# Gates of the experts in DRAM, regrouped by four expert tiles: 2.5 KB pieces for the loads, 512-byte pieces for the stores

## The chip, the core and the metric

The kernel runs on one core of one Trainium2 chip. The metric is the time on the device, in microseconds (us), of one execution of the whole program. All data are 32-bit floats.

## What is computed

The reference is one decoder layer over 1,024 tokens of width 1,024. A mixing layer (spatial gating and differential attention) comes first. After it stands the part that matters here, an expert layer (PEER) with 128 x 128 = 16,384 experts, each one row of two tables:

```
def peer(h, w_query, sub_keys, expert_u, expert_v):
    q = (hf @ w_query).reshape(T, PEER_HEADS, 2, PEER_HALF)
    scores = jnp.einsum('thcd,hcnd->thcn', q, sub_keys)
    s1, i1 = lax.top_k(scores[:, :, 0], PEER_TOPK)
    s2, i2 = lax.top_k(scores[:, :, 1], PEER_TOPK)
    ...
    top_s, pos = lax.top_k(cand_s, PEER_TOPK)
    gates = jax.nn.softmax(top_s, axis=-1)
    ...
        u = expert_u[idx_b]
        act = jax.nn.gelu(jnp.einsum('thkd,td->thk', u, x_b))
        vv = expert_v[idx_b]
        return jnp.einsum('thk,thkd->td', g_b * act, vv)
```

Each token picks 16 experts in each of 8 heads. The output is the sum of the picked rows of `expert_v`, weighted by gate times gelu of the product with the row of `expert_u`.

## The kernel before

The kernel splits the 8 tiles of 128 tokens in two. For the first 3 tiles (`NG`) it fetches the picked rows: GpSimd issues an indirect DMA of 128 rows of 4 KB for each pick (`Rows.fetch`, L94, 6 buffers), and VectorE multiplies and adds them (`Rows.use`, L112 and L117). For the other 5 tiles (`ND`, 640 tokens, `TD`) it computes all experts densely. The experts lie in 128 expert tiles (`ETILES`) of 128.

**The stage of the up product** is in `route_and_up`, one slot for each expert tile `e`. In a slot

- SyncE loads the weight columns of a later tile (512 KB, L241);
- ScalarE rounds them to the matmul's format (`col_hi`, L286) and VectorE takes the rest (`col_lo`, L481);
- TensorE makes the product of a tile with 640 tokens in three passes (L389) into one of two PSUM buffers;
- ScalarE applies gelu to it (L373) and stores it in DRAM as `expert_act` (L343, 320 KB), from one of two buffers.

Between these the slots 20 to 99 also make the gates. The dense gate table has a value for each of 128 x 128 experts and each token. Per group `g` of 8 tokens (`GT`) ScalarE computes one factor (L328, L332, `second_gates`), VectorE the other (L586, the comparison in `first_hots`), TensorE multiplies them (L436), and ScalarE copies the product into `g_buf` (L316, `gates_copy`). Four groups make a block of 32 tokens (`GBLK`); `g_buf` then holds, on each of 128 partitions, 128 expert tiles x 32 tokens, 16 KB. ScalarE issues its store of 2 MB to DRAM (`gates_out`, L339), 20 of them in all. `g_buf` is one buffer, so the first copy of the next block waits until the store has landed:

```
                elif g % 4 == 0:
                    act.wait_ge(g_stored, 16 * (g // 4))
```

The order of ScalarE in the slot with the last copy of a block is: round the columns, issue the store of the last gelu result, copy of a gate group, `second_gates`, issue of the gate store, gelu. An issue of a DMA is an instruction on the queue of ScalarE like every other.

**The stage of the down product** is `down_and_finish`. It runs over 32 groups (`NGROUP`) of four expert tiles (`GROUP`). For each tile SyncE loads the gelu result (L701, 320 KB), the rows of `expert_v` (L703, 512 KB), and a quarter of the gates of the next group (L693, 320 KB, 5 token blocks x 4 tiles x 32 tokens). Gate buffers are `g_raw` and `h_rows_then_gates`; those of results and rows are two each, both in `stage`. VectorE multiplies result and gate (L841), takes the low part of `v` (L845) and of the product (L849); ScalarE rounds the high parts (L741, L743); TensorE sums 4 tiles into the output for 640 tokens (L774, 120 matmuls a group). Two token tiles don't stay in PSUM and are added by VectorE (L828). Between these VectorE uses fetched rows (L117), spread by a fixed schedule. The loads for the tile after next wait for `coef_lo` and `vlo_done`, when VectorE is through with the buffers. The first group's four gate loads are issued back to back in the up stage (L270).

In DRAM the gates lie as `(block, partition, expert tile, token)`: a store writes 16 KB in one piece for each partition, a load reads pieces of 4 tiles x 32 tokens, 512 bytes.

Of the kernel before, what the change touches and what calls it, by code (L numbers as in the profile page):

```python
# [30 lines left out]
P = 128  # L31
# [9 lines left out]
ETILES = NKEY  # L41
# [3 lines left out]
GBLK = 32  # L45
# [5 lines left out]
TD = ND * P  # L51
# [104 lines left out]
def loop(nc, eng, start, end):  # L156

    return nc.Fori(start, end, engines=[eng.engine], hint_back_edge=True)


def route_and_up(nc, h_hi, h_lo, stage, columns, ident, cols, keys_t, v_cols, v_in, a_in, g_raw, g_in, scores, act_d, gate_d, rows):
# [5 lines left out]
    with ExitStack() as ctx:  # L167
# [9 lines left out]
        g_buf = sb("g_buf", [P, ETILES, GBLK])  # L177
# [41 lines left out]
        g_done, g_copied, g_stored = sem("g_done"), sem("g_copied"), sem("g_stored")  # L219
# [5 lines left out]
        def isint(x):  # L225
            return isinstance(x, int)
# [4 lines left out]
        @block.sync  # L231
        def _(sp):

            sp.dma_start(raw[:, 0], cols[2]).then_inc(raw_in[0], 16)
            sp.dma_start(keys, keys_t).then_inc(keys_in, 16)

            def load_ahead(n, b):

                sp.wait_ge(lo_done, n + 2)
                nxt = cols[n + 3] if isint(n) else cols[bass.ds(n + 3, 1)].rearrange("o p c n -> (o p) c n")  # L240
                sp.dma_start(raw[:, 1 - b], nxt).then_inc(raw_in[1 - b], 16)  # L241

            with loop(nc, sp, 0, HEADS) as u:
                load_ahead(2 * u, 0)
                for c in range(2):
                    sp.wait_ge(sc_copied, 2 * u + c + 1)
                    dst = scores[NG:, bass.ds(u, 1), :, c, :].rearrange("a h t n -> t (a h) n")
                    sp.dma_start(dst, sc_out[:, c, NG:]).then_inc(sc_stored[c], 16)
                load_ahead(2 * u + 1, 1)
            for c in range(2):  # L250
                sp.wait_ge(sc_stored[c], 16 * HEADS)

            def next_scores(i):

                if i >= 2:
                    sp.wait_ge(head_read, NG * HEADS + i - 1)
                sp.dma_start(sc_in[:, i % 2], heads[NG * HEADS + i]).then_inc(sc_loaded[i % 2], 16)

            next_scores(0)
            next_scores(1)  # L260
            for e in range(ETILES):
                if e + NQ + 3 <= last_n:
                    load_ahead(e + NQ, e % 2)
                if e % 2 and e // 2 + 2 < ND * HEADS:
                    next_scores(e // 2 + 2)
                g = e - LAG - 1
                if g == GROUPS + 4:
                    sp.wait_ge(g_stored, 16 * (GROUPS // 4))
                    for part in gate_parts(gate_d, 0):
                        sp.dma_start(g_raw[0][:, part[0]].rearrange("p b j t -> p b (j t)"), part[1]).then_inc(g_in[0], 16)  # L270

            sp.wait_ge(lo_done, NQ + ETILES)
            for b in range(2):
                sp.dma_start(stage[:, (2 + b) * D:(3 + b) * D], v_cols[b]).then_inc(v_in[b], 16)

            for b in range(2):
                sp.wait_ge(res_out[b], 16 * ETILES // 2)
            for b in range(2):
                sp.dma_start(stage[:, b * TD:b * TD + TD], act_d[b]).then_inc(a_in[b], 16)

        @block.scalar
        def _(act):
# [53 lines left out]
            def gates_out(blk):  # L336

                act.wait_ge(g_copied, 4 * blk + 4)
                act.dma_start(gate_d[blk], g_buf[:]).then_inc(g_stored, 16)  # L339

            def act_out(e):
                act.wait_ge(res_done, e + NQ + 1)
# [3 lines left out]
            for e in range(ETILES):  # L346
                n, b = e + NQ, e % 2
                if n + 1 <= last_n:
                    next_hi(n, b, n // 2)
                if e:  # L350
                    act_out(e - 1)
                if e == 2:
                    act.wait_ge(tile_routed, 1)
                    nc.scalar.activation(rows.gate[:], rows.gate[:], ACT.Exp).then_inc(exp_done, 1)
                r = e // 16 - 1
                if e % 16 == 0 and 0 <= r < ND:
                    act.wait_ge(tile_routed, r + 2)
                    nc.scalar.activation(expd[:].rearrange("p h k -> p (h k)"), shifted[:], ACT.Exp).then_inc(exp_done, 1)
                if e == gelu_at:
                    rows.gelu(act, nc)  # L360
                copied, made = e - LAG - 1, e - LAG + 1
                if 0 <= copied < GROUPS and copied % 4:
                    gates_copy(copied)
                if 0 <= made < GROUPS:
                    second_gates(made)
                if 0 <= copied < GROUPS and copied % 4 == 0:
                    gates_copy(copied)
                if 0 <= e - LAG - 1 < GROUPS and (e - LAG - 1) % 4 == 3:
                    gates_out((e - LAG - 1) // 4)
                act.wait_ge(up_done, n + 1)  # L370
                if e >= 2:
                    act.wait_ge(res_out[b], 16 * (e // 2))
                nc.scalar.activation(res[:, b, 0:TD].rearrange("p (a t) -> p a t", a=2), ps_up[:, b, :, 0:HD],  # L373
                                     ACT.Gelu_apprx_tanh).then_inc(res_done, 1)
# [252 lines left out]
GROUP = 4  # L627
NGROUP = ETILES // GROUP


def gate_parts(gate_d, m):


    n = TD // GBLK // GROUP
    for i in range(GROUP):
        b = slice(n * i, n * i + n)
        yield b, gate_d[b, :, bass.ds(GROUP * m, GROUP), :].rearrange("b p j t -> p b (j t)")


def down_and_finish(nc, stage, act_d, gate_d, v_cols, v_in, a_in, g_raw, g_in, x_mid, gain, out, rows):  # L640
# [5 lines left out]
    with ExitStack() as ctx:  # L646
# [38 lines left out]
        @block.sync  # L685
        def _(sp):
            def gates_in(m, p, j):


                if j == 0 and not (isinstance(m, int) and m < 1):  # L690
                    sp.wait_ge(coef, GROUP * m)
                b, src = list(gate_parts(gate_d, m + 1))[j]
                sp.dma_start(g_raw[1 - p][:, b].rearrange("p b j t -> p b (j t)"), src).then_inc(g_in[1 - p], 16)  # L693

            def load(m, j):
                e = GROUP * m + j
                b = j % 2
                if isinstance(m, int) and m == 0 and j < 2:
                    return
                sp.wait_ge(coef_lo, e - 1)  # L700
                sp.dma_start(a_raw[:, b], act_d[bass.ds(e, 1)].rearrange("o p t -> (o p) t")).then_inc(a_in[b], 16)  # L701
                sp.wait_ge(vlo_done, e - 1)
                sp.dma_start(v_raw[:, b], v_cols[bass.ds(e, 1)].rearrange("o p d -> (o p) d")).then_inc(v_in[b], 16)  # L703

            def group(m, p, last=False):
                for j in range(GROUP):
                    load(m, j)
                    if not last:
                        gates_in(m, p, j)

            sp.wait_ge(rows.consumed, Rows.U_STEPS)
            group(0, 0)
            group(1, 1)
            with loop(nc, sp, 1, NGROUP // 2 - 1) as w:
                group(2 * w, 0)
                group(2 * w + 1, 1)
            group(NGROUP - 2, 0)
            group(NGROUP - 1, 1, last=True)

            for i, t in enumerate(final):  # L720
                if i >= 2:
                    sp.wait_ge(out_ready, i - 1)
                else:
                    sp.wait_ge(coef_lo, ETILES)
                sp.dma_start(x_rows[:, i % 2], x_mid[t * P:t * P + P]).then_inc(x_in[i % 2], 16)
                if i >= 1:
                    sp.wait_ge(out_ready, i)
                    sp.dma_start(out[final[i - 1] * P:final[i - 1] * P + P], result(final[i - 1])).then_inc(stored, 16)
            sp.wait_ge(out_ready, TT)
            sp.dma_start(out[final[-1] * P:final[-1] * P + P], result(final[-1])).then_inc(stored, 16)  # L730
            sp.wait_ge(stored, 16 * TT)
# [1255 lines left out]
def build(nc, t, scratch="Internal"):  # L1987

    dram = lambda n, s: nc.dram_tensor(n, s, F32, kind=scratch).ap()
# [1 line left out]
    tbl = dram("distance_rows", (HEADS_A, P, RLEN))  # L1991
    scores = dram("scores", (TT, HEADS, P, 2, NKEY))
    act_d = dram("expert_act", (ETILES, P, TD))
    gate_d = dram("expert_gate", (TD // GBLK, P, ETILES, GBLK))
    with ExitStack() as ctx:
        sb = lambda n, s, d=F32: ctx.enter_context(nc.sbuf_tensor(n, s, d))
        v_in = [ctx.enter_context(nc.semaphore(n)) for n in ("v_in0", "v_in1")]
# [3 lines left out]
        with ExitStack() as inner:  # L2001
# [24 lines left out]
            g_raw = [g[:, 0:g_size].rearrange("p (b j t) -> p b j t", j=GROUP, t=GBLK) for g in (g_first, h_rows_gates)]  # L2026
            g_in = [ctx.enter_context(nc.semaphore(n)) for n in ("g_in0", "g_in1")]
# [16 lines left out]
```

## Time and profile before

| | |
|---|---|
| time, median of 3 runs | 2998.75 us (2998.01 to 3003.87) |
| the profiled execution: its own time | 3005.83 us |
| its span on the core | 3004.1 us |
| busy: TensorE, VectorE, ScalarE, GpSimd | 2764.7, 2385.3, 1268.5, 1098.4 us |
| DMA: packets, bytes, mean rate | 309134, 794.26 MB, 264 GB/s |
| first to last issue of a gate store (L339) | 1131.3 to 1835.9 us |
| first to last gate load of the down stage (L693) | 2048.9 to 2925.6 us |

The table is read as follows: the span is the time from the first to the last instruction of one profiled execution. Busy times lie beside each other, so a stage is read from its own windows, not from the sum. A DMA queue is named by its number: q0 carries the row fetches of GpSimd, q1 the transfers that SyncE issues, q10 those that ScalarE issues. The share of a queue is the time that its packets took, over 16 engines' span.

### The profile page before, as it was taken

How to read it: one execution, taken by the hardware profiler on the slowest of the kernel's cores; microseconds unless marked ns; L12 is line 12 of the kernel's file. 1: busy time of each engine (PE TensorE's matmuls, PEld its weight loads, DVE VectorE, ACT ScalarE, POOL GpSimd, SP SyncE). 2: the span in 40 equal slices, each digit the busy share in tenths (PEclk: the TensorE clock that was granted, in tenths of full speed). 3: DMA queues.
4: the chain of work that ended last, by engine and by line, in shares of the span. 5: the costliest groups of instructions: out<-in, count | busy, mean ns of one | idle time of the engine just before them, and what ended most of it. 6: DMA issues, size and time to landing. Idle time of an engine off the chain costs nothing. (4 is left out here: it accounts for less than half of the span.)

```text
span 3004.1 us, 42916 instructions
## 1 busy us (share of the span) xinstructions
PE 2764.7 (92%) x15167; PEld 2418.1 (80%) x15167; DVE 2385.3 (79%) x4150; ACT 1268.5 (42%) x2390; POOL 1098.4 (37%) x779
## 2 busy tenths in 40 slices
PE   7999699887997999999999999997999999999998
PEld 4779466666786999999999999995777778777786
DVE  3612466545989899999999886777999999999998
ACT  4111255422122169898989894222222222222222
POOL 0000000001112444444444565663555555555552
PEclk8999677899998999999999999998999999999999
DMA  7710000313344778888888999999999999999997
GB/s 266 259 70 0 31 0 0 113 63 122 109 131 156 248 255 303 285 307 290 301 291 296 346 390 387 374 361 332 376 383 376 389 389 384 379 388 389 385 383 269
DMA packets 309134, 794.26 MB, mean 264 GB/s; under 512 B 26592, under 2 KB 125568, under 8 KB 304896
## 3 DMA queue, kind: packets, MB, share of 16 engines
q0 software_dynamic: 110592, 402.70, 37.1%
q1 hardware_dynamic: 175936, 301.73, 28.2%
q10 hardware_dynamic: 22464, 88.09, 7.2%
q8 instruction: 70, 1.15, 0.1%
q14 instruction: 72, 0.59, 0.1%
HBM read 694.11 MB, written 98.30 MB: 264 GB/s over the span
## 5 line engine op out<-in xcount | busy, mean ns | idle before, releaser
L94 POOL DMA_INDIRECT fetched<-u_rows,row_index x384 | 579.6, 1509 | 755.6 <-DVE row_act L112 640.1
L94 POOL DMA_INDIRECT fetched<-v_cols,row_index x384 | 514.9, 1341 | 411.7 <-DVE row_sum L117 365.8
L389 PE MATMUL ps_up<-h_hi,col_hi 128*128 128x320 f32 (+1 forms) x2288 | 560.2, 325 | 75.8 <-DVE col_lo L481 47.6
L389 PE MATMUL ps_up<-h_hi,col_lo 128*128 128x320 f32 (+1 forms) x2288 | 551.2, 321 | 3.4 <-issue 3.4
L389 PE MATMUL ps_up<-h_lo,col_hi 128*128 128x320 f32 (+1 forms) x2288 | 551.1, 321 | 0.3 <-issue 0.3
L112 DVE CUSTOM_DVE_ANT_0 fetched<-fetched,h_rows_then_gates 128x1024 f32<-128x1024 f32 x384 | 470.2, 1224 | 78.5 <-DMA fetched<-u_rows,row_index 29.9
L117 DVE SCALAR_TENSOR_TENSOR row_sum<-fetched,row_act,row_sum 128x1024 f32<-128x1024 f32 x381 | 487.3, 1279 | 1.1
L389 PEld LDWEIGHTS ps_up<-h_hi,col_hi 128*128 128x128 f32 x2288 | 391.0, 191 | 91.4 <-issue 72.8
L774 PE MATMUL ps_y<-v_hi,coef_hi 128*128 128x512 f32 x1280 | 403.5, 397 | 65.1 <-DVE coef_lo L849 62.0
L741 ACT ACTIVATE v_hi<-stage 128x1024 fp32r<-128x1024 f32 x128 | 135.9, 1062 | 652.2 <-DMA stage<-v_cols 652.2
L389 PEld LDWEIGHTS ps_up<-h_hi,col_lo 128*128 128x128 f32 x2288 | 393.6, 191 | 14.9 <-issue 3.7
L389 PEld LDWEIGHTS ps_up<-h_lo,col_hi 128*128 128x128 f32 x2288 | 393.9, 191 | 11.6 <-issue 0.4
L774 PE MATMUL ps_y<-v_lo,coef_hi 128*128 128x512 f32 x1280 | 399.5, 394 | 0.0
L774 PE MATMUL ps_y<-v_hi,coef_lo 128*128 128x512 f32 x1280 | 398.6, 393 | 0.0
L774 PEld LDWEIGHTS ps_y<-v_hi,coef_hi 128*128 128x128 f32 x1280 | 241.8, 191 | 125.3 <-issue 58.2
L774 PEld LDWEIGHTS ps_y<-v_lo,coef_hi 128*128 128x128 f32 x1280 | 244.3, 191 | 51.8
L774 PEld LDWEIGHTS ps_y<-v_hi,coef_lo 128*128 128x128 f32 x1280 | 243.2, 190 | 51.5
L332 ACT ACTIVATE second_gate<-key_distance,gate_t,minus_gate_t 128x128 f32<-128x128 f32 x640 | 255.7, 482 | 2.7
L481 DVE TENSOR_TENSOR col_lo<-stage,col_hi 128x1024 fp32r<-128x1024 f32 x142 | 173.6, 1222 | 70.4 <-ACT col_hi L286 55.6
L373 ACT ACTIVATE stage<-ps_up 128x640 f32<-128x640 f32 x128 | 89.7, 700 | 304.6 <-PE ps_up L389 282.1
L328 ACT ACTIVATE key_distance<-iota,idx_t 128x128 f32<-128x128 f32 x640 | 195.5, 392 | 16.4 <-DVEq L586 12.9
L845 DVE TENSOR_TENSOR v_lo<-stage,v_hi 128x1024 fp32r<-128x1024 f32 x128 | 156.3, 1221 | 36.2 <-ACT v_hi L741 35.7
(237 smaller groups left out, 3640.2 us busy)
## 6 DMA issues: line engine op xcount, KB each, us to landing
stage<-cols SPq DMA_DIRECT2D x144, 512.0 KB
stage<-v_cols SPq DMA_DIRECT2D x128, 512.0 KB
expert_act<-stage ACTq DMA_DIRECT2D x128, 320.0 KB
expert_gate<-g_buf ACTq DMA_DIRECT2D x20, 2048.0 KB
stage<-expert_act SPq DMA_DIRECT2D x128, 320.0 KB
g_raw<-expert_gate SPq DMA_DIRECT2D x64, 320.0 KB
h_rows_then_gates<-expert_gate SPq DMA_DIRECT2D x64, 320.0 KB
z_n<-w_ada SPq DMA_DIRECT2D x32, 512.0 KB, 6.6
```

The source lines that it names most:

```text
L94: nc.gpsimd.indirect_dma_start(self.buf[:, n % NBUF], None, rows, bass.IndirectOffsetOnAxis(ap=self.at[:, tile, k:k + 1], axis=0)).then_in ...
L112: nc.vector.tensor_tensor_reduce(out=row, in0=row, in1=self.h[:, tile], scale=1.0, scalar=0.0, op0=ALU.mult, op1=ALU.add, accum_out=pick). ...
L117: nc.vector.scalar_tensor_tensor(out=total[:, tile], in0=row, scalar=pick, in1=total[:, tile], op0=ALU.mult, op1=ALU.add).then_inc(self.co ...
L328: far = nc.scalar.activation(distance[:, t], iota[:], ACT.Abs, bias=idx_t[:, 1, t0 + t:t0 + t + 1], scale=-1.0)
L332: hot = nc.scalar.activation(second_gate[:, g % 2, t], distance[:, t], ACT.Relu, bias=gate_t[:, t0 + t:t0 + t + 1], scale=minus_gate_t[:, ...
L373: nc.scalar.activation(res[:, b, 0:TD].rearrange("p (a t) -> p a t", a=2), ps_up[:, b, :, 0:HD], ACT.Gelu_apprx_tanh).then_inc(res_done, 1)
L389: mm = pe.matmul(ps_up[:, b, half, 0:width], w[:, b, k], h[:, k, a:a + width], start=(k == 0 and i == 0), stop=(k == DC - 1 and i == 2))
L481: nc.vector.tensor_tensor(c_lo[:, n % 2], raw[:, n % 2], c_hi[:, n % 2].bitcast(F32), ALU.subtract).then_inc(lo_done, 1)
L741: nc.scalar.activation(v_hi[:, p, j], v_raw[:, b], ACT.Copy).then_inc(vhi_done, 1)
L774: mm = pe.matmul(slot(d)[:, half], c[:, p, j, d * P:d * P + P], v[:, p, j, half * HALF:half * HALF + HALF], start=opens and j == 0 and i = ...
L845: nc.vector.tensor_tensor(v_lo[:, p, j], v_raw[:, b], v_hi[:, p, j].bitcast(F32), ALU.subtract).then_inc(vlo_done, 1)
```

## The change

Only the layout of the gates in DRAM changes, and with it the access patterns of their store and their loads. It is now `(group of four expert tiles, partition, block, tile in the group, token)`. A load of a quarter of a group's gates finds its 5 blocks behind each other, 2,560 bytes for each partition, and reads 128 pieces where it read 640. A store of a block finds its 32 groups far apart and writes 32 pieces of 512 bytes for each partition, 4,096 pieces where one was a partition's whole 16 KB. Bytes, number of DMAs, their queues, waits and order are the same.

```diff
@@ gates_out
                 act.wait_ge(g_copied, 4 * blk + 4)
-                act.dma_start(gate_d[blk], g_buf[:]).then_inc(g_stored, 16)
+                act.dma_start(gate_d[:, :, blk].rearrange("m p j t -> p m (j t)"),
+                              g_buf[:].rearrange("p (m j) t -> p m (j t)", j=GROUP)).then_inc(g_stored, 16)
@@ gate_parts
     n = TD // GBLK // GROUP
     for i in range(GROUP):
         b = slice(n * i, n * i + n)
-        yield b, gate_d[b, :, bass.ds(GROUP * m, GROUP), :].rearrange("b p j t -> p b (j t)")
+        src = gate_d[bass.ds(m, 1), :, b].rearrange("o p b j t -> (o p) (b j t)")
+        yield b, src
@@ gates_in (and the same at L270)
-                sp.dma_start(g_raw[1 - p][:, b].rearrange("p b j t -> p b (j t)"), src).then_inc(g_in[1 - p], 16)
+                sp.dma_start(g_raw[1 - p][:, b].rearrange("p b j t -> p (b j t)"), src).then_inc(g_in[1 - p], 16)
@@ build
-    gate_d = dram("expert_gate", (TD // GBLK, P, ETILES, GBLK))
+    gate_d = dram("expert_gate", (NGROUP, P, TD // GBLK, GROUP, GBLK))
```

## Rows read from the trace of the kernel before

**Rows 1.** Window of the down stage: busy us of each engine (instructions)

```profile
core 0: us, PE busy (x) PEld busy (x) DVE busy (x) ACT busy (x) POOL busy (x), PEclk, DMA share, GB/s
2100.00:2900.00 800.00, 762.85 (x3293) 623.82 (x3293) 758.41 (x724) 189.92 (x220) 456.74 (x340) 0.99 1.04 383
```

**Rows 2.** Waits of 2100:2900: us in total, times, longest us

```profile
ACT v_hi L741 <- DMA stage<-v_cols: 578.3, 110, 8.4
PE ps_y L774 <- DVE coef_lo L849: 37.1, 20, 4.2
DVE v_lo L845 <- ACT v_hi L741: 28.7, 33, 1.7
DVE acc L828 <- PE ps_y L774: 8.9, 6, 2.4
DVE stage L841 <- DMA stage<-expert_act: 0.7, 2, 0.4
```

**Rows 3.** DMA queues of 2100:2900: packets, MB, share of 16 engines

```profile
q0 software_dynamic: 48691, 177.31, 57.7%
q1 hardware_dynamic: 103577, 129.37, 46.0%
```

**Rows 4.** Window with the gate stores: busy us of each engine (instructions)

```profile
1130.00:1836.00 706.00, 681.05 (x4873) 678.20 (x4872) 640.54 (x1437) 622.84 (x1437) 350.42 (x218) 0.99 0.87 315
```

**Rows 5.** ScalarE's waits in 1130:1836

```profile
ACT stage L373 <- PE ps_up L389: 31.8, 40, 6.0
ACT g_buf L316 <- DMA expert_gate<-g_buf: 18.4, 13, 3.2
ACT expd L358 <- DVEq L614: 14.3, 4, 3.8
ACT key_distance L328 <- DVEq L586: 8.6, 3, 3.9
```

**Rows 6.** ScalarE in order of time around one gate store

```profile
1463.38 2.44 ACT L328 ACTIVATE key_distance<-iota,idx_t 128x128 f32<-128x128 f32 x8
1465.85 0.49 ACT L332 ACTIVATE second_gate<-key_distance,gate_t,minus_gate_t 128x128 f32<-128x128 f32 x1
1465.87 0.34 ACTq L339 DMA_DIRECT2D expert_gate<-g_buf  x1
1466.25 2.79 ACT L332 ACTIVATE second_gate<-key_distance,gate_t,minus_gate_t 128x128 f32<-128x128 f32 x7
1469.49 0.70 ACT L373 ACTIVATE stage<-ps_up 128x640 f32<-128x640 f32 x1 [0.45 <-PE ps_up L389]
1470.10 1.05 ACT L286 ACTIVATE col_hi<-stage 128x1024 fp32r<-128x1024 f32 x1
...
1478.00 1.02 ACT L316 ACTIVATE g_buf<-ps_g 128x1024 f32<-128x1024 f32 x1 [1.03 <-DMA expert_gate<-g_buf]
1478.92 0.70 ACT L373 ACTIVATE stage<-ps_up 128x640 f32<-128x640 f32 x1
```

**Rows 7.** DMA queues of 712:714.8, stores of 512-byte pieces (scores)

```profile
q1 hardware_dynamic: 1264, 0.64, 76.3%
```

**Rows 8.** DMA queues of 1470:1477.4, one gate store of before in flight

```profile
q10 hardware_dynamic: 264, 2.38, 76.2%
```

**Rows 9.** DMA queues of 960:1100, where q10 carries only gelu results

```profile
q10 hardware_dynamic: 2413, 5.49, 10.4%
```

**Rows 10.** DMA queues of 1466:1478, from issue to landing of the store of rows 6

```profile
q10 hardware_dynamic: 284, 2.41, 47.7%
q0 software_dynamic: 274, 0.99, 26.3%
q1 hardware_dynamic: 288, 0.66, 16.9%
```

**Rows 11.** Issues and loads of the gates: duration ns min/median/max, first and last start us

```profile
L693 SPq DMA_DIRECT2D g_raw<-expert_gate x60: 379/384/442, 2061.6 to 2895.2; - x60
L339 ACTq DMA_DIRECT2D expert_gate<-g_buf x20: 338/338/375, 1131.3 to 1835.9; - x20
L270 SPq DMA_DIRECT2D g_raw<-expert_gate x4: 592/1278/5581, 1873.2 to 1876.4; - x4
```

**Rows 12.** SyncE's queue in order of time, around those four loads

```profile
1872.79 0.33 SPq L241 DMA_DIRECT2D stage<-cols  x1
1873.17 8.86 SPq L270 DMA_DIRECT2D g_raw<-expert_gate  x4
1882.07 0.74 SPq L241 DMA_DIRECT2D stage<-cols  x1
```

**Rows 13.** SyncE's queue near the start, loads of 128 pieces of 4 KB

```profile
58.80 1.40 SPq L1146 DMA_DIRECT2D z_n<-w_ada  x3
```

**Rows 14.** DMA queues of 739:749.7, scores stores beside row fetches

```profile
q0 software_dynamic: 887, 3.23, 81.6%
q1 hardware_dynamic: 1309, 0.65, 20.3%
```

**Rows 15.** Windows around the four loads of L270: busy us of each engine (instructions)

```profile
1866.00:1880.00 14.00, 14.00 (x98) 14.00 (x97) 9.59 (x15) 3.30 (x4) 8.38 (x7) 1.00 1.03 384
1880.00:1900.00 20.00, 20.00 (x138) 20.00 (x137) 13.94 (x21) 5.07 (x6) 10.82 (x8) 1.00 1.04 398
```

More of the change, by code:

```diff
@@ L269, in _ @@
                     for part in gate_parts(gate_d, 0):
-                        sp.dma_start(g_raw[0][:, part[0]].rearrange("p b j t -> p b (j t)"), part[1]).then_inc(g_in[0], 16)
+                        sp.dma_start(g_raw[0][:, part[0]].rearrange("p b j t -> p (b j t)"), part[1]).then_inc(g_in[0], 16)
             sp.wait_ge(lo_done, NQ + ETILES)
```

## The prediction

> **What bounds the kernel now.** The change touches two stretches, so I read the windows and the waits of each, then the DMA queues inside them.
>
> In the down stage three things are nearly full at once. In 800 us TensorE is busy 763, VectorE 758, and the DMA engines' share is 1.04 [rows 1]. The waits say who is late: TensorE waits for VectorE's `coef_lo` (37.1 us), VectorE waits 28.7 us for ScalarE's `v_hi`, and ScalarE for the landing of `v_cols` 110 times [rows 2]. ScalarE is busy 190 of 800 us, so what ends the chain at its start is the DMA. VectorE's whole idle time is 800 - 758 = 42 us, of which 28.7 + 0.7 come from late transfers [rows 1, 2]. That caps what faster transfers can give: about 30 us in 800, 33 us over the whole stage of some 900 us.
>
> In the stretch with the gate stores TensorE is busy 681 of 706 us [rows 4] and is the bound. ScalarE is close behind with 623. The issues of the first and the last of 20 stores are 704.6 us apart [rows 11], 37.1 us a store. Per store ScalarE is busy 32.7 us, waits 31.8 / 19 = 1.7 us for TensorE, 18.4 / 19 = 1.0 us for the store itself and (14.3 + 8.6) / 19 = 1.2 us for VectorE's queue [rows 5]. So ScalarE may lose 2.7 us a store (the first two) at least, 3.9 us if its waits for VectorE shrink when it is late, before it sets the pace. Around one store [rows 6]: issued at 1465.87, and the next copy into `g_buf` waits 1.03 us and starts at 1478.00. The store takes 12.1 us to land, and ScalarE has other work for 11.1 us of them.
>
> **The change, part by part.**
>
> *Price of a piece.* While two stores of 512-byte pieces run nearly alone, 1,264 packets take 76.3% of 16 engines for 2.8 us: 34.2 / 1264 = 27 ns each [rows 7]. The results go in 2,560-byte pieces: 10.4% x 140 x 16 = 233 us for 5.49 MB, that is 2,145 pieces, 109 ns at most, since the small packets of the semaphores are in the share [rows 9]. In the store's window q10 took 76.2% x 7.4 x 16 = 90.2 us for 2.38 MB, which is 128 pieces of 16 KB and some 110 of results; less 110 x 0.109 this leaves 78 / 128 = 0.61 us for each 16 KB [rows 8].
>
> The Trainium skill, "DMA: Bandwidth & Descriptors", Specifications, gives 512 B as the least size for line rate; by it neither stores nor loads would change and the result would be no change. The rows give 512 / 27 = 19 bytes per ns against 27 for the large pieces, so I go by them.
>
> *Loads.* Five pieces of 27 ns (135) become one of at most 109: 26 ns x 128 / 16 = 0.21 us of all engines less for a load, 26 us for 124 loads in the down stage. With the queue that full [rows 3], this shortens the landing of `v_cols` behind it, which shows in VectorE's wait. It can't take more than the 33 us above, and what comes out of VectorE's wait is partly met by VectorE's own work. There is a second effect of the same sign: beside row fetches a small piece gets a turn about as often as a 4 KB one. In one window q0 moved 887 packets, q1 1,309 small ones, and the 0.65 MB took the whole 10.7 us [rows 14]. A gate load of 40 small pieces on each engine stands ahead of the next `v_cols` in the same queue; 8 larger ones let it through sooner. I take -22 us for the stage, between -8 (the saving is met by other waits) and -33.
>
> *Stores, engine time.* 32 x 27 = 864 ns replace 614: 250 ns x 128 / 16 = 2.0 us more a store. TensorE, not the DMA, is the bound (DMA share 0.87 [rows 4]), so this costs only through the landing. Between issue and landing the other queues moved 0.99 + 0.66 MB with 26.3 + 16.9% of 12 x 16 us, which is 5.2 us of all engines [rows 10]; the store's own 2.1 MB takes 4.9, the rest is lead and results behind it. The landing becomes about 14 us. ScalarE's wait grows from 1.0 to 3.0 us, about what it can spare (2.7). If nothing else happened, this part would cost 0 to 10 us, I take 6.
>
> *Stores, the issue itself.* This is the term that decides. ScalarE's issue takes 338 ns now [rows 11], with 8 pieces for each engine. After the change it has 256. What does a queue do that gets so many? The only place is L270: four loads of 640 pieces (40 on each engine) behind each other. They hold SyncE's queue 8.86 us, the last issue alone 5.58 us [rows 11, 12], though each takes 0.38 us where it stands alone [rows 11]. Three loads of 128 pieces go out in 1.40 us, 0.33 to 0.5 each [rows 13]. So it is the number of pieces not yet moved, not that of DMAs, that holds the issue, and it held from the third load: something like 80 pieces for each engine fit. I take 70. Then ScalarE stands at L339 until 256 - 70 = 186 pieces an engine have moved: 186 x 27 ns = 5.0 us, plus 5.2 us for the other queues' work, which comes first or in turn with it [rows 10], plus a lead of about 1 us: 11 us. It had queued work ahead: the seven activations after the issue run 1466.25 to 1469.04 [rows 6], so 3.2 us of it is covered. Stall: 8 us a store. Behind it stand gelu of the slot (L373), the next rounding (L286) and the next result store, and for these wait TensorE and, by `col_lo`, VectorE. The 1.0 us wait for landing goes, since the store is almost done when ScalarE comes free.
>
> ScalarE can spare 2.7 to 3.9 us of it, 3.3 in the middle. As ScalarE lags, the row fetches and column loads that share the engines are held back too, and part of the 5.2 us falls away; I put 0.9 us for that. A stall of S us then costs S - 4.2 a store: 3.8 us, x 19 = 72 us. TensorE's buffers cover the first lag once: the rounding at 1470.10 and 1.22 us of `col_lo` are done by 1472.4 and needed near 1478.5 [rows 6], 6 us. Net +66 us.
>
> Ends of this term: pieces alone, 1 + 5.0 us, stall 2.8, just what ScalarE spares: 0. At the other end, in the stretch held at L270, 1873.2 to 1882.1, the queue let some 120 pieces an engine go in 8.9 us, 74 ns each [rows 12]: 13.8 us for 186, with the lead 14.8 us, stall 11.6, (11.6 - 4.2) x 19 - 6 = +135.
>
> *Sum.* +66 - 22 = +44 us on the profiled execution: 3006 becomes 3050. It lies 7.1 us over the median of the runs shown, so the forecast is 2998.75 + 44 = 3043 us. SyncE's four loads at L270 no longer hold its queue (8 pieces each); TensorE is busy all the time there [rows 15], so this gives nothing.
>
> **The rivals.**
>
> *The issue doesn't hold ScalarE (ends faster).* Mechanism: the queue takes any number of pieces at once, and what held L270 was something that comes with several DMAs. Then only the 2.0 us remain, +6, and the loads give -22: 2983 us. For it: L339 and L343 have never been seen to take over 375 ns [rows 11], no row shows one DMA with more than 40 pieces an engine. Against it: L270, at 5.58 us. The sign turns where (S - 4.2) x 19 - 6 = 22: a stall of 5.7 us, an issue held for 8.9. Near it the two parts cancel: about 2999 us.
>
> *The small pieces queue in turn with everything.* The 512-byte pieces go at the pace of rows 14 or of L270, not at 27 ns: +135 - 22 = +113, 3112 us. For it: rows 14, where 82 pieces an engine took 10.7 us. Against: in the window of the store only 1.65 MB of others is there to take turns with [rows 10], since VectorE is busy with routing and asks for no rows.
>
> *The loads give nothing.* VectorE is dense between its waits and its idle time moves from `v_hi` to row fetches. Then +66 - 8 = +58, 3057 us; it is inside the forecast's own range.
>
> The skill's page "DMA: Bandwidth & Descriptors", Queues, rings and completion order, says an engine drains a whole packet of several descriptors from a ring before it switches. Rows 14 show about three small packets for two large ones, nearer to turns of single pieces; by that rule the store would lose less to its neighbours, and the forecast would move to its lower half.
>
> **How the numbers follow.** 0.50 for the forecast (its own range 3015 to 3075), 0.13 for the pace of the neighbours (3075 to 3125), 0.27 for an issue that hardly holds (2965 to 2992), 0.10 for the two parts cancelling (2993 to 3015). The range 2976 to 3105 leaves out some 0.1 at each end. What a measurement of this kernel can tell from no change is 0.2%, 6 us: faster 0.27, same 0.07, slower 0.66.
>
> **What would show it.** The issue of L339 in ScalarE's queue: 8 to 13 us where I am right, under 1 us in the first rival. ScalarE's wait for `expert_gate` at L316 near nothing where right, about 3 us a store in the rival. Stores 40 to 42 us apart instead of 37.1, TensorE's idle time in that stretch up from 25 us to about 90, at `col_hi` or `ps_up`. In the down stage q1 with about 56,000 packets (110 x 512) fewer in 800 us, VectorE's wait for `v_hi` at a third, the stage some 22 us shorter. L270 at about 0.35 us each. I am wrong in sign if the queue is deeper than I read from one place with four DMAs.

## The result and the profile after

The changed kernel takes 3029.30 us (median of 4 runs, 3020.13 to 3035.04) against 3001.31 us for the kernel before (4 runs): 1.0089 times, 95% interval 1.0059 to 1.0120. It is 28 us slower. The forecast was 3043 us; the sign came out as forecast, and the time lies inside the stated range.

The page of the changed kernel, its head, the clock, and the queues:

```profile
span 3018.4 us, 42916 instructions
...
PE 2762.8 (92%) x15167; PEld 2420.5 (80%) x15167; DVE 2385.4 (79%) x4150; ACT 1258.4 (42%) x2390; POOL 1116.7 (37%) x779
...
PEclk9999688888998999999999998999999999999999
...
q0 software_dynamic: 110592, 402.70, 36.7%
q1 hardware_dynamic: 110400, 301.73, 26.9%
q10 hardware_dynamic: 101824, 88.09, 8.5%
```

The same bytes go in other pieces: q1 (SyncE) has 65,536 packets fewer than before, q10 (ScalarE) 79,360 more. Over the whole span the busy times barely move, so the difference is mainly in who waits. The profiled execution took 3020.13 us, the fastest of the four; its span is 14 us longer than that of before. The stage sizes below belong to it.

The issues of the gates' transfers in the changed kernel (duration ns min/median/max, first and last start), and those of the results' stores from 1,670 us on:

```profile
L695 SPq DMA_DIRECT2D h_rows_then_gates<-expert_gate x64: 328/333/1437, 2098.3 to 2938.4; - x64
L339 ACTq DMA_DIRECT2D expert_gate<-g_buf x20: 389/389/397, 1125.0 to 1878.7; - x20
L270 SPq DMA_DIRECT2D g_raw<-expert_gate x4: 432/432/472, 1922.8 to 1924.3; - x4
```

```profile
L344 ACTq DMA_DIRECT2D expert_act<-stage x20: 338/338/17005, 1672.3 to 1885.4; - x20
```

From the first to the last gate store it is now 753.7 us; before, by the same count, 704.6 [rows 11]: 49 us lost. From the first to the last gate load of the down stage it is 840.1 us, before 876.7 (2048.9 to 2925.6): 37 us gained. Between the last gate store and the first gate load it is 7 us longer (219.6 against 213.0); behind the 20th store, too, an issue is held. The store's own issue takes 0.39 us. It is the next issue, that of the gelu result (L344), that takes up to 17 us. I call that a hold.

What ScalarE waits for in 1130:1860 of the changed kernel, against [rows 5]:

```profile
ACT key_distance L328 <- issue: 109.8, 15, 16.2
ACT L359 <- issue: 18.8, 4, 6.1
ACT key_distance L328 <- DVEq L587: 5.1, 4, 1.5
ACT stage L374 <- PE ps_up L390: 1.3, 4, 0.4
```

The label "issue" stands for time in which the engine waited for nothing that the profile shows; here an issue on its own queue had not returned. The waits for `expert_gate` and nearly all for TensorE are gone. In their place stand 128.6 us behind an issue that took long to return.

ScalarE in order of time around the 10th store and around one of the last five:

```profile
1465.02 0.39 ACTq L339 DMA_DIRECT2D expert_gate<-g_buf  x1
1465.40 2.79 ACT L332 ACTIVATE second_gate<-key_distance,gate_t,minus_gate_t 128x128 f32<-128x128 f32 x7
1468.09 0.69 ACT L374 ACTIVATE stage<-ps_up 128x640 f32<-128x640 f32 x1
1468.68 1.05 ACT L286 ACTIVATE col_hi<-stage 128x1024 fp32r<-128x1024 f32 x1
1468.81 5.49 ACTq L344 DMA_DIRECT2D expert_act<-stage  x1
1474.40 2.45 ACT L328 ACTIVATE key_distance<-iota,idx_t 128x128 f32<-128x128 f32 x8 [4.67 <-issue]
...
1742.56 0.39 ACTq L339 DMA_DIRECT2D expert_gate<-g_buf  x1
...
1746.35 15.44 ACTq L344 DMA_DIRECT2D expert_act<-stage  x1
1761.89 2.44 ACT L328 ACTIVATE key_distance<-iota,idx_t 128x128 f32<-128x128 f32 x8 [14.63 <-issue]
```

There are two regimes. The store at 1465 holds ScalarE until 1474.3, 9.3 us after its issue, the one at 1742.6 until 1761.8, 19.2 us after. The starts of the stores split nearly the same way, here the first 15, and the last 6:

```profile
L339 ACTq DMA_DIRECT2D expert_gate<-g_buf x15: 389/389/397, 1125.0 to 1651.0; - x15
```

```profile
L339 ACTq DMA_DIRECT2D expert_gate<-g_buf x6: 389/389/389, 1651.0 to 1878.7; - x6
```

The first 14 intervals sum to 526.0 us, the last 5 to 227.7. In the kernel before the 15th store starts at 1652.0, so the same stretches were 520.7 and 183.9 us. Of the 49 us only 5 are lost in the first 14 periods, 44 in the last five. Of these five the first lasts 43.3 us (43.4 before) and loses nothing; the store at its start still has the short hold. The next three lose 12 to 14 us each, the last 5. What differs around the late stores: from slot 80 on the schedule asks for 3 or 4 fetched rows a slot instead of 2 or 3, and the row fetches go on while a store is out. From 1466 to 1475 q0 moved 151 packets, from 1745 to 1765 it moved 1,301.

The down stage in 2100:2900 of the changed kernel, busy us, VectorE's waits, and the queues, against [rows 1 to 3]:

```profile
2100.00:2900.00 800.00, 776.45 (x3379) 635.56 (x3380) 785.43 (x754) 198.84 (x233) 491.83 (x347) 0.99 1.02 397
```

```profile
DVE v_lo L847 <- ACT v_hi L743: 10.3, 21, 3.1
DVE acc L830 <- PE ps_y L776: 2.4, 1, 2.4
```

```profile
q0 software_dynamic: 49583, 180.57, 57.0%
q1 hardware_dynamic: 50043, 136.53, 44.5%
```

VectorE is busy 785 us instead of 758 in the 800; its wait for `v_hi` fell from 28.7 to 10.3 us, that for TensorE from 8.9 to 2.4. The engines moved 397 GB/s instead of 383. From the first to the last gate load, before and after:

```profile
2048.90:2925.60 876.70, 826.75 (x3553) 675.73 (x3554) 826.82 (x792) 210.93 (x245) 488.91 (x364) 0.98 1.03 380
2098.30:2938.40 840.10, 813.80 (x3543) 666.17 (x3544) 824.78 (x792) 209.18 (x245) 516.49 (x364) 0.99 1.02 396
```

VectorE does the same 792 instructions; its idle time falls from 49.9 to 15.3 us, which is 34.6 of the 37 us.

### The profile page after: what moved, and what is told of

Same layout as the page of the kernel before. It is cut to its first block and busy times, and to the rows that moved or that the text cites. A ratio compares the mean times of both kernels' runs of the same rounds, so it can differ in the third digit from the quotient of the medians.

```text
span 3018.4 us, 42916 instructions
## 1 busy us (share of the span) xinstructions
PE 2762.8 (92%) x15167; PEld 2420.5 (80%) x15167; DVE 2385.4 (79%) x4150; ACT 1258.4 (42%) x2390; POOL 1116.7 (37%) x779
## 5 line engine op out<-in xcount | busy, mean ns | idle before, releaser
L94 POOL DMA_INDIRECT fetched<-u_rows,row_index x384 | 571.3, 1488 | 820.5 <-DVE row_act L112 702.0
L94 POOL DMA_INDIRECT fetched<-v_cols,row_index x384 | 541.6, 1410 | 348.4 <-DVE row_sum L117 301.1
L437 PE MATMUL ps_g<-second_gate,first_hot 128*128 128x128 f32 x1280 | 163.2, 283 | 34.3 <-ACT g_buf L316 33.5
```

Source lines behind the costliest of these rows:

```text
L94: nc.gpsimd.indirect_dma_start(self.buf[:, n % NBUF], None, rows, bass.IndirectOffsetOnAxis(ap=self.at[:, tile, k:k + 1], axis=0)).then_in ...
L437: mm = pe.matmul(ps_g[:, b, t], first_hot[:, b, t], second_gate[:, b, t], start=True, stop=True)
```

## The experiments

All ratios are against the kernel before, run on the same chip, with their 95% interval. A difference in us "by the ratio" is what the ratio makes of 3001 us.

**Small loads again.** The stores stay as changed. The blocks get room for 6 tiles, so that pieces of 512 bytes no longer touch:

```diff
-    gate_d = dram("expert_gate", (NGROUP, P, TD // GBLK, GROUP, GBLK))
+    gate_d = dram("expert_gate", (NGROUP, P, TD // GBLK, GROUP + 2, GBLK))[:, :, :, 0:GROUP]
```

> The changed kernel with its stores of 512-byte pieces, but the gates padded in memory (6 tiles of room for every 4), so that the loads again read 512-byte pieces as before. Theory (ScalarE's next issue is held by a store of 256 pieces an engine; the loads give their gain apart from it): the up stage keeps its loss of about 49 us, the down stage loses its gain of about 37, so +45 to +60 us over the kernel before, near 3050; the next issue after the store (gelu result, L344) still held 5 to 17 us, the four first gate loads held again for some 9 us together. Rival (the stage after the stores gets shorter only because it starts later and rows are fetched ahead): the down stage stays short with small loads, total near 3030.

3064.69 us, 1.0186 (1.0156 to 1.0216): +56 us by the ratio. The stores still hold L344 by up to 17.5 us, and the gain of the down stage is gone (VectorE's wait for `v_hi` 25.5 us in 750; 879.8 us from the first to the last gate load, 2112.0 to 2991.8). This is the loss of the stores by itself. The five pieces of a load start 768 bytes apart here and 2 MB apart in the kernel before, and the stage is as long in both; so the loads' gain belongs to the size and number of the pieces and not to how far apart they lie. The four first gate loads (L270) were held 5.4 us together, less than the 9 expected.

**One large store.** The loads stay as changed, the store writes 16 KB pieces. The gates then lie permuted and the output is not the reference's; bytes, waits and order stay.

```diff
-                act.dma_start(gate_d[:, :, blk].rearrange("m p j t -> p m (j t)"), ...
+                act.dma_start(gate_d.rearrange("m p k j t -> (m p k j t)").rearrange("(b p n) -> b p n", b=TD // GBLK, p=P)[blk], ...
```

> The changed kernel with its loads of 2.5 KB pieces, but the store writes each partition's 16 KB in one piece as before (to other places than the loads read, so the gate values are permuted and the output isn't the reference's; bytes, waits and order are those of the changed kernel). Theory: the up stage is that of before (stores 37.1 us apart, issue 0.34 us), the down stage keeps its gain of 30 to 37 us: 2960 to 2970 us. Rival (the down stage gains because the up stage moved): about 3000 us.

2966.88 us, 0.9875 (0.9838 to 0.9911): 38 us faster, the gain of the loads by itself. In 2100:2880 VectorE is busy 773 of 780 us. With the run before: +56 - 38 = +18, somewhat below the 28 measured (the two intervals together leave room for +4 to +32). So the two halves of the change add up within the noise.

**The held issue moved.** In the slot behind a gate store the gelu result is stored after `second_gates`:

```diff
-                if e:
+                late = 0 <= e - LAG - 1 <= GROUPS and (e - LAG - 1) % 4 == 0 and e > LAG + 1
+                if e and not late:
                     act_out(e - 1)
...
                     second_gates(made)
+                if late:
+                    act_out(e - 1)
```

> The changed kernel, where in the slot after each gate store the store of the last gelu result is issued after the second gates instead of ahead of them, some 5.7 us later. Theory (the issue behind the store is held for 5 to 9 us and everything behind it on ScalarE): the hold falls into time in which ScalarE has work, the held issue shrinks to under 2 us, stores 37.5 us apart, up stage within 10 us of before, down stage keeps its gain: 2965 to 2980 us. Rival (the loss is the later landing of the store, that is engine time of small pieces): the wait comes back at the next copy into the gate buffer, 4 to 7 us a store, total 3015 to 3035 us.

3013.28 us, 1.0020 (1.0004 to 1.0036): outside the theory's range, and just under the rival's. ScalarE's first waits in 1130:1860, and its copies that waited for the 16th and 17th store:

```profile
ACT g_buf L316 <- DMA expert_gate<-g_buf: 73.5, 15, 13.7
```

```profile
1723.58 1.02 ACT L316 ACTIVATE g_buf<-ps_g 128x1024 f32<-128x1024 f32 x1 [12.82 <-DMA expert_gate<-g_buf]
1769.39 1.02 ACT L316 ACTIVATE g_buf<-ps_g 128x1024 f32<-128x1024 f32 x1 [13.64 <-DMA expert_gate<-g_buf]
```

The first 15 stores go from 1136.2 to 1657.0, 520.8 us, as before (520.7): with the hold out of the way these lost nothing more. The last five intervals sum to 216.7 us (227.7 in the changed kernel, 183.9 before), and there the wait came back at the copy into `g_buf`: the store itself lands late, and moving the hold saves only 11 of the 44 us. The theory fell for these.

**Larger pieces in the store.** 2 KB (64 pieces an engine) and 1 KB (128), apart from each other; gates permuted, so that the output is again not the reference's:

```diff
+                act.dma_start(... "(b c p n) -> b p c n", b=TD // GBLK, p=P, n=512)[blk], ...   # 2 KB; n=256 for 1 KB
```

> The changed kernel with the gate store in pieces of 2 KB instead of 512 bytes, 64 for each DMA engine, each piece of a partition far from the next (the gates land in a permuted order, so the output isn't the reference's; loads as changed). Theory (the issue behind the store is held while more than some 70 pieces an engine are queued, and small pieces take turns with row fetches): nothing is held, the next issue takes 0.34 us in all 20 cases, the stage of the stores is as long as with 16 KB pieces, 705 us between first and last store; total 2960 to 2975 us. Rival (a store that is spread over many addresses is slow by itself): stores more than 38 us apart, next issue held.

2991.66 us, 0.9954 (0.9935 to 0.9973).

> As the run with 2 KB pieces, with 1 KB: 128 pieces for each DMA engine, output again permuted. Theory: the hold is the time until all but some 70 of 128 have gone, so under 3 us in the first 15 stores, and in the last five, where row fetches are always queued and a piece goes only about every 0.07 to 0.2 us, 4 to 10 us; total 2965 to 2985 us. Rival (the hold goes by bytes, 2 MB, not by pieces): 5 and 16 us as with 512 bytes, total near 3029.

3005.79 us, 1.0009 (0.9996 to 1.0021). The results' stores up to 1670 us, with 2 KB and then with 1 KB pieces:

```profile
L344 ACTq DMA_DIRECT2D expert_act<-stage x60: 338/338/351, 1107.0 to 1657.2; - x60
```

```profile
L344 ACTq DMA_DIRECT2D expert_act<-stage x60: 338/339/2709, 1110.5 to 1663.7; - x60
```

Up to there holding goes by the number of pieces: none with 64 an engine, at most 2.7 us with 128, 7.0 with 256, all for 2 MB. This part of the expectations is met. The times are not: they are 17 and 21 us over the top of their ranges, and 25 and 39 us over the large store, because the last stores land late (with 1 KB pieces the next issue is also held there, by up to 11.7 us). With 2 KB pieces, one of them and the copy behind it:

```profile
1738.37 0.39 ACTq L339 DMA_DIRECT2D expert_gate<-g_buf  x1
...
1759.54 1.02 ACT L316 ACTIVATE g_buf<-ps_g 128x1024 f32<-128x1024 f32 x1 [10.88 <-DMA expert_gate<-g_buf]
```

This one landed after 21.2 us. Among rows without pause the 16 KB store of the kernel before landed in 13.4 us at most (1764.57 to 1778.01), a 1 KB store in 23.5 (1732.88 to 1756.36), and a 512-byte one in 23.9 (1745.47 to 1769.39, of the run with the moved issue).

**Few rows beside the last stores.** The changed kernel with another spread of the up stage's rows over the slots:

```diff
-    per_slot = [2] * 16 + [2, 3] * 32 + [4] * 16 + [3, 3, 4, 3] * 8
+    per_slot = [2] * 16 + [2, 3] * 32 + [1] * 24 + [6] * 24
```

> The changed kernel with the rows of the up stage spread otherwise: 1 instead of 4 (and 3) a slot in slots 80 to 103, 6 a slot in the 24 slots after. Theory (in the last five stores each piece waits its turn behind 4 KB row pieces): stores 16 to 20 hold the next issue for 4 to 6 us as the first fifteen do, not 15 to 17, and their intervals fall from 46 to about 37 us; slots 104 to 127 get slower (6 rows are 8.4 us of VectorE against 7.0 of TensorE), so that the total may be up or down by 20 us from 3029. Rival (the hold of 16 us belongs to the shorter slots without gates work on VectorE, whatever the DMA queues carry): holds stay at 15 us.

3055.49 us, 1.0175 (1.0151 to 1.0199). The results' stores from 1670 us on, and the last six gate stores:

```profile
L344 ACTq DMA_DIRECT2D expert_act<-stage x21: 338/338/1782, 1678.1 to 1853.3; - x21
```

```profile
L339 ACTq DMA_DIRECT2D expert_gate<-g_buf x6: 389/390/411, 1657.3 to 1839.5; - x6
```

The hold falls from 17.0 to 1.8 us, the last five intervals from 227.7 to 182.2 us (183.9 in the kernel before). The rival is out. The hold is also shorter than the 4 to 6 us expected: from 1699.6 to 1705.2, the hold of the first of these stores, q0 moved no packet at all, and beside each of the first fifteen stores it did. What differs there is the row traffic and VectorE's work on the rows (busy 73 of 180 us, 140 in the kernel before). That work alone stretches nothing: the kernel before has it too, with large pieces, and its stores keep their pace. So it takes both, small pieces and queued rows. The total is 26 us over the changed kernel, somewhat more than announced. From the last gate store to the first gate load it is 290.9 us (1839.5 to 2130.4) instead of 219.6; with 6 rows a slot the DMA engines' share is 0.97 in 1840:2110, VectorE is busy 204 of 270 us and TensorE 223. Which of them sets the pace there was not tried.

**Gate loads on ScalarE's queue,** on the kernel before with its small loads, to part price from place in the queue:

```diff
 def split(m, p, j, last=False):   # ScalarE
...
+                if not last:
+                    gates_in(m, p, j)
```

> The kernel before with its old layout and 512-byte loads; in the down stage the gate loads are issued by ScalarE instead of SyncE, so they stand on a queue of their own and not ahead of the next results and rows of v. If the loads' gain is the price of small pieces (27 against 21 ns per 512 bytes), nothing changes: 2995 to 3003 us. If it is that a load of 40 small pieces an engine, taking turns with row fetches, holds up the v_cols load behind it, most of the gain comes here too: 2970 to 2985 us, with VectorE's wait for v_hi down from 29 to about 10 us in the same 800 us.

3213.66 us, 1.0699 (1.0649 to 1.0748). This edit measured something else: the last quarter of a group's gates is asked for only behind the last tile of the group before, and VectorE waits for `g_raw` and `h_rows_then_gates` for 178 us in 750. Asked for earlier, with `((0, 1), (2,), (3,), ())[j]` as the parts that tile `j` asks for:

> The kernel before (old layout, 512-byte loads), with the gate loads of the down stage issued by ScalarE, two quarters in the first tile of a group, one each in the second and third, so that they are asked for no later than a tile after SyncE asked for them. It repairs the run before this one in which they came too late. If the loads' gain of 39 us is the price of small pieces, this gives nothing: 2998 to 3008 us on this count, VectorE's wait for v_hi 25 to 30 us in 800. If it is their place ahead of v_cols in SyncE's queue, most of the gain comes here: 2970 to 2985 us. A third way out: on a queue of their own they take more turns from row fetches and v_cols, and the gates land late: VectorE waits for g_raw, and the time is over 3010 us.

3039.23 us, 1.0121 (1.0084 to 1.0158): the third way out. Waits in 2100:2900:

```profile
ACT v_hi L739 <- DMA stage<-v_cols: 483.5, 103, 7.6
...
DVE stage L843 <- DMA h_rows_then_gates<-expert_gate: 33.3, 11, 7.3
DVE stage L843 <- DMA g_raw<-expert_gate: 25.8, 8, 8.9
...
DVE v_lo L847 <- ACT v_hi L739: 4.8, 8, 1.0
```

With the small gate loads out of SyncE's queue VectorE's wait for `v_hi` drops from 28.7 to 4.8 us, which fits that their place ahead of `v_cols` matters. It is not shown: VectorE waits 59 us for gates that land late and is slower as a whole, which also makes room for `v_cols`. How much of the 38 us is price and how much is place stays open.

**Mixed layout.** With the moved issue, blocks 15 to 19 keep the old layout: 16 KB pieces for the last five stores, and small pieces for one of four loads.

```diff
+                if blk < TD // GBLK - LARGE:
+                    act.dma_start(gate_d[0][:, :, blk].rearrange("m p j t -> p m (j t)"), ...
+                else:
+                    act.dma_start(gate_d[1][blk - (TD // GBLK - LARGE)], g_buf[:]).then_inc(g_stored, 16)
```

> The changed kernel with the late result store (after the second gates in the slot behind a gate store), and with the last five blocks of gates (stores 16 to 20) kept in the old layout: 16 KB pieces for their store and 512-byte pieces for their quarter of the loads; blocks 0 to 14 as changed. Theory (with the late result store the first 14 periods already were those of before, and all its loss came from the last stores, whose small pieces take turns with a full queue of row fetches): stores 37.1 us apart, stage of the stores within 3 us of before, three quarters of the loads' gain (39 us) left: 2968 to 2980 us. Rival (ring turns are not the cause, the last slots are slow by the late result store): last intervals still 45 us, total near 3010.

2982.29 us (2972.34 to 2992.35), 0.9929 (0.9909 to 0.9948): 21 us faster than the kernel before by the ratio, so faster than both kernels of this document; 2 us over the range expected. Its profile, of the fastest of its six executions:

```profile
L340 ACTq DMA_DIRECT2D expert_gate<-g_buf x15: 389/398/419, 1124.9 to 1645.6; - x15
...
L704 SPq DMA_DIRECT2D h_rows_then_gates<-late_gate x16: 383/384/443, 2048.7 to 2891.2; - x16
...
L343 ACTq DMA_DIRECT2D late_gate<-g_buf x5: 338/338/363, 1689.0 to 1828.7; - x5
```

From the first to the last store it is 703.8 us, as before; from the first gate load (2041.6) to the last 849.6, 27 us shorter, three quarters of 37.

**The same without the moved issue.**

> The mixed layout (blocks 15 to 19 in the old layout) with the result store at its old place. Theory: the first 15 stores hold the next issue 4 to 7 us as in the changed kernel and cost 8 us over before, the last five cost nothing, the loads give three quarters of 39: 2985 to 2993 us, some 8 us more than with the late result store. Rival (a hold of 5 us is fully covered, since ScalarE is not the bound there): the same time as with the late result store, 2980 to 2984 us.

2987.68 us, 0.9944 (0.9926 to 0.9962). The first 15 stores:

```profile
L340 ACTq DMA_DIRECT2D expert_gate<-g_buf x15: 389/389/397, 1125.0 to 1654.7; - x15
```

They take 529.7 us against 520.7. The time is in the theory's range. The profile shows 9 us, where the same 15 stores of the changed kernel lost 5; the medians lie 5 us apart with overlapping intervals, so the moved issue's share is not settled by the times.

## Why the prediction was right, point by point

**The hold exists, one issue later.** I had L339 itself stand for 11 us. It returns in 0.39 us and the next DMA of the engine stands: in L270 too the first of four issues returned in under 0.7 us. The place made the hold cheaper. Gelu and the next rounding are ahead of L344 in the queue, so they run, and TensorE gets its `col_hi`. The hold ended 9.3 us after the store's issue at 1465, forecast 11; of these ScalarE had work for 4.7 us (until 1469.7), where I had 3.2.

**The number of pieces that fit.** My 70 pieces an engine came from one place. The runs with 64 (no hold), 128 (2.7 us) and 256 (7.0) bear out that there is such a bound. The queues of the changed kernel, from the store's issue to the end of the hold, 1465.02:1474.3 and 1742.56:1761.79:

```profile
q10 hardware_dynamic: 3466, 1.77, 63.3%
q10 hardware_dynamic: 2640, 1.42, 24.2%
```

That is 217 and 165 pieces an engine at most, so some 40 and 90 of the 256 were left when the held issue returned. My 70 lies in the middle of them; one fixed number it is not.

**Size of the stores' term: near by luck.** Forecast +66 us, with 3.8 us in each of 19 periods. Measured 49 in the profile, 56 by the run with small loads. The sum is near, its parts are not: 0.4 us in each of the first 14 periods, 44 in the last five.

In the first 14 the rule "a stall of S costs S - 4.2" held and the stall was mis-sized. I took S = 8; ScalarE stood 4.67 us behind the hold at 1465, which by the rule costs 0.5 us, and 0.4 was measured. Had all stores gone like that, the rule would give (4.7 - 4.2) x 19 - 6 = +3.5 us for them and, with -22 for the loads, some 2980 us: a faster kernel, as in my rival with a short hold. So the forecast sign did not come from the mechanism that I had put first. I had read the other queues' work from the window around one store, at 1466, where only 1.65 MB of it was there [rows 10], and taken it for all 19 periods.

What made the kernel slower is the rival that I had set aside, with the step that VectorE is busy with routing and asks for no rows. It holds well enough for 15 stores and not for the last five, whose holds end 19.2 to 21.6 us after the store's issue. There the pieces went one in 19.2 us / 165 = 0.12 us. I had read 74 ns for that pace at L270, taking 120 pieces an engine for what went in 8.9 us. The kernel before shows less in 1873.2:1882.1:

```profile
q1 hardware_dynamic: 1490, 1.20, 42.1%
```

These are 93 pieces an engine, 96 ns each; with 186 pieces and the lead of 1 us that makes 18.8 us, near the holds of the last stores. The run with few rows shows that it is the rows that set this pace.

**The loads' term.** Forecast -22, cap -33; measured -38 (0.9875) and -37 in the profile. The price of a piece was somewhat low: q1's share for more bytes fell, from 46.0% for 129 MB to 44.5% for 137 MB. An estimate from these: 45.5 us of one engine for a MB before and 41.7 after, 490 for 129 MB, which is 31 us of all 16 in the 800 or 0.28 us a load, where I had 0.21. The cap was wrong: I allowed only VectorE's waits for late transfers, taken from 800 us. From the first to the last gate load its wait for `v_hi` fell from 35.0 to 10.3 us, and its wait for TensorE, which I had left out, from 9.7 to 2.4. That the second comes from TensorE's own wait for `coef_lo` is my reading; no run parts them.

**The sum.** +66 - 22 = +44 against +49 - 37 = +12 in the profiled execution, which was the fastest of its four, and +28 by the medians. Both terms were off in the direction that favours the change. Where the other runs lose the 9 us that the profiled one doesn't, no trace shows.

**The signs named ahead.** L339 stands 8 to 13 us: no, 0.39, the next issue stands. ScalarE's wait for `expert_gate` near nothing: yes. Stores 40 to 42 us apart: 37.6 in the mean of the first 14, 45.5 of the last five. TensorE's idle time up from 25 us to about 90: 60 (busy 689 of the 749 us of 1130:1879). q1 with about 56,000 packets fewer: 53,534. `v_hi` at a third: 10.3 of 28.7. The stage 22 us shorter: 37. L270 at 0.35 us: 0.43.

**The rivals.** An issue that doesn't hold is out. Turns with the neighbours are the case in a quarter of the stores, and these make nearly all of the loss. "The loads give nothing" is out.

**Pieces of 512 bytes at line rate.** The Trainium skill, "DMA: Bandwidth & Descriptors", Specifications, gives 512 B as the least size for line rate. The runs show otherwise: with few rows in the way, in 1466:1475 of the changed kernel, q10 moved 3,852 packets and 2.00 MB with 73.3% of the engines, 27 ns a packet, as [rows 7].

## What to carry to other kernels

A layout that favours the reader is paid for by the writer: count pieces per DMA engine on both sides, and for each look at what shares the engines there. A DMA of 128 or 256 pieces an engine made the next issue on its engine wait here (up to 2.7 and 7.0 us among few rows, 11.7 and 17.0 among many), so put work, not an issue, behind it. Where queued row fetches never paused, the store that an engine waits for landed soonest in the largest pieces; here it paid to use both layouts, each where its side has room.

## What was not expected of the hardware

Landing among queued 4 KB row pieces: up to 13.4 us for 2 MB in 16 KB pieces, but about 21 us in 2 KB, 23 in 1 KB (the last store 29) and 24 in 512-byte pieces. From 2 KB down the piece size hardly matters, though the number of pieces goes from 64 to 256 an engine. Plain turns of one piece against one row would make it grow far more. An estimate: by [rows 3] a row piece takes 57.7% x 800 x 16 / 48691 = 152 ns, so the rows alone would take 10 us beside 64 pieces and 39 beside 256. In 1745:1765 of the changed kernel, while one such store was out, the queues moved:

```profile
q0 software_dynamic: 1301, 4.72, 58.1%
q10 hardware_dynamic: 4143, 2.26, 36.7%
```

Three small packets passed for one of the rows, where [rows 14] had 1.5 for one. The Trainium skill, "DMA: Bandwidth & Descriptors", Queues, rings and completion order, has an engine drain several descriptors of a ring before it switches. These rows speak against turns of one for one; they don't show how long a turn is, and what sets its length was not tried.

The second is TensorE's clock. The stretch of the last stores in the kernel before and in the changed one:

```profile
1670.00:1850.00 180.00, 175.31 (x1249) 174.33 (x1248) 140.46 (x200) 145.31 (x334) 112.07 (x80) 0.99 0.99 382
1670.00:1900.00 230.00, 191.44 (x1279) 189.74 (x1277) 140.15 (x200) 144.59 (x333) 106.66 (x80) 0.90 0.84 302
```

And the end of one hold of the changed kernel, which lasts until 1761.8:

```profile
1746.00:1762.00 16.00, 13.55 (x97) 13.29 (x95) 8.13 (x12) 1.37 (x3) 8.11 (x7) 1.00 1.05 400
1762.00:1769.00 7.00, 0.40 (x2) 0.43 (x3) 0.00 (x0) 6.97 (x19) 0.00 (x0) 0.64 0.53 178
1769.00:1789.00 20.00, 20.00 (x129) 20.00 (x129) 17.36 (x23) 19.93 (x49) 10.73 (x8) 0.87 0.73 245
```

TensorE works through most of the hold and stands at its end and behind it. In the 7 us from 1762, in which it stands, the granted clock is 0.64, between the levels of 2.4 and 1.2 GHz, and in the 20 us after, with TensorE busy throughout, still 0.87. Over the whole stretch it is 0.90 against 0.99; in the run with few rows, in 1670:1850, it is 0.99. Busy time per matmul is 150 ns against 140 before, so by this estimate about 12 of the 44 us lost there are slower matmuls, not waits.
